# Transposes of normalised tiles and mixer tiles moved from TensorE to DMAs issued by SyncE, with the order of work rearranged, in a hybrid mLSTM and sparse-attention decoder layer

### Which function is being tuned?

```python
x = x + 0.5 * swiglu(rmsnorm(x, ffn1_norm), ffn1_w1, ffn1_w3, ffn1_w2)   # D = 1024, D_FF = 2816
h = rmsnorm(x, mix_norm)
x = x + hybrid_mixer(h, ...)                                             # below
x = x + 0.5 * swiglu(rmsnorm(x, ffn2_norm), ffn2_w1, ffn2_w3, ffn2_w2)
out = rmsnorm(x, final_norm)

def swiglu(x, w1, w3, w2):
    return (silu(x @ w1) * (x @ w3)) @ w2

def hybrid_mixer(h, ...):
    mq, mk, mv, mo, mi, mf, nq, kc, vc, ks, vs, kw, vw, ng = split(h @ w_in)
    mq, mk = split(silu(causal_conv(concat(mq, mk), conv_w)))
    hm = mlstm_chunkwise(mq, mk, mv, mi, mf)                  # 4 heads x 128
    hm = head_rmsnorm(hm, ml_gn) * sigmoid(mo)
    hn = native_sparse_attention(nq, kc, vc, ks, vs, kw, vw, ng, ...)   # compressed, selected, window
    return concat(hm, hn) @ w_out
```

### What was edited?

Every transpose on TensorE and every ScalarE copy behind it goes. A normalised tile is transposed from nh to hT or h2T by a DMA that SyncE issues when the tile is ready, and the square of the tile after next waits for that DMA. The mixer's output is transposed by the DMA that loads it, eight per block in place of four plain ones, and the output projection reads it from hT. In the order: the projections of kc and vc come ahead of nq, the compression is merged behind them, before the rest of the mixer, its weights are loaded in five pieces, and the state update of an mLSTM chunk is an item of its own (ls) behind the closing of the chunk. One wait for the store of gfs moves from the first tile of aT to the seventh (GFS_F).

```diff
-P_ENTRIES = ["mqA", "mvA", "mqB", "mvB", "mkA", "moA", "mkB", "moB", "nqA", "nqB", "kcvc", "kskw", "vt", "G"]
+P_ENTRIES = ["mqA", "mvA", "mqB", "mvB", "mkA", "moA", "mkB", "moB", "kcvc", "nqA", "nqB", "kskw", "vt", "G"]
...
-                    if grp == 0 and nm == "mq":
-                        put(0.45, "trm", k, 6)
...
-        for grp in range(4):
-            todo += [("pf", "nq", grp, 0), ("pf", "nq", grp, 1)]
-        for nm in ("kc", "vc", "ks", "kw"):
-            todo += [("pf", nm, 0, 0), ("pf", nm, 0, 1)]
+        todo = [("pf", nm, 0, tg) for nm in ("kc", "vc") for tg in range(2)]
+        todo += [("pf", "nq", grp, tg) for grp in range(4) for tg in range(2)]
+        todo += [("pf", nm, 0, tg) for nm in ("ks", "kw") for tg in range(2)]
...
-                if 0 <= t - 2 < 8:
-                    put(0.45, "tr", k + 1, t - 2)
...
+def compress_items(s):
+
+    out = []
+    if s == 0:
+        out.append((4, ("cb", s)))
+    for kvi in range(2):
+        out += [(4.5, ("ch", s, kvi, hc)) for hc in range(2)]
+        out.append((1.5, ("cw", s, kvi)))
+    return out
...
-        put(4, "lb", s, c)
+        put(2.5, "lb", s, c)
         put(1.5, "le", s, c)
+        if c < 15:
+            put(1.5, "ls", s, c)
...
-    e0 = before_us(dense, b1, 30.0)
+    e0 = before_us(dense, marks[("kv", 3)], 45.0)
...
-    order = plain[:u1] + [("cl", 0)] + plain[u1:b0]
-    order += merged(dense, b0, e0, mixer_items(0)) + [("wl", 4), ("cl", 1)] + plain[e0:b1]
-    order += merged(dense, b1, e1, mixer_items(1)) + plain[e1:]
+    order = []
+    at = 0
+    for n in range(5):
+        upto = marks[("uv", 1)] + 12 * n
+        order += plain[at:upto] + [("cl", 0, n)]
+        at = upto
+    order += plain[at:marks[("kv", 1)]]
+    order += merged(dense, marks[("kv", 1)], marks[("uv", 2)], compress_items(0))
+    order += merged(dense, marks[("uv", 2)], e0, mixer_items(0)) + [("wl", 4)]
+    at = e0
+    for n in range(5):
+        order += [("cl", 1, n)] + plain[at:at + 2]
+        at += 2
+    order += plain[at:marks[("kv", 3)]]
+    order += merged(dense, marks[("kv", 3)], marks[("in", 4)], compress_items(1))
+    order += merged(dense, marks[("in", 4)], e1, mixer_items(1)) + plain[e1:]
...
         if was[0] == "sq":
-            return nh[n % 2], (S("tr"), was[1:])
+            return nh[n % 2], (S(f"hTd{was[2] % 2}"), was[1:])
         if was[0] == "x1":
-            return nh[n % 2], (S("trm"), was[1:])
+            return nh[n % 2], (S(f"h2d{was[2] % 2}"), was[1:])
...
-            e.wait_ge(S("hTc"), k, 4 * tg + 3)
+            if fc == 0:
+                for t in (4 * tg + 2, 4 * tg + 3):
+                    e.wait_ge(S(f"hTd{t % 2}"), k, t)
...
-            e.wait_ge(S("h2c"), k, 4 * tg + 3)
+            if (name, grp) == ("mq", 0):
+                for t in (4 * tg + 2, 4 * tg + 3):
+                    e.wait_ge(S(f"h2d{t % 2}"), k, t)
...
         def wo(k, t):
-            e.wait_ge(S("mc"), k, t)
+            e.wait_ge(S(f"mt{t // 2}"), k, t // 2 * 2 + 1)
...
-                    ins = pe.matmul(bk[:, :], lhsT=stg[t % 4][:, kk * 128:(kk + 1) * 128],
+                    ins = pe.matmul(bk[:, :], lhsT=hT[:, t, kk, :],
...
-            if c < 15:
-                e.wait_ge(S("lkw"), s, c)
-                for pr in range(2):
-                    bk = mbank(("lst", s, c, pr), (S("lC"), s, c, pr))
...
+        def ls(s, c):
+            e.wait_ge(S("lkw"), s, c)
+            for pr in range(2):
+                bk = mbank(("lst", s, c, pr), (S("lC"), s, c, pr))
...
+        def norm_transposed(it):
+            kind, k, t = it
+            e.wait_ge(S("hn"), *it)
+            src = nh_of(it)[0]
+            if kind == "sq":
+                if k:
+                    e.wait_ge(S("v"), k - 1, 21, 1)
+                if BLK[k][0] == "f2":
+                    e.wait_ge(S("wo"), k, t, 1)
+                sp.dma_start_transpose(out=hT[:, t, :, :], in_=src[:]).then_inc(S(f"hTd{t % 2}").sem, S(f"hTd{t % 2}").mark16(k, t))
+            else:
+                if k:
+                    e.wait_ge(S("pf"), k - 1, "gi", 0, 1)
+                sp.dma_start_transpose(out=h2T[:, :, t * 128:(t + 1) * 128], in_=src[:]).then_inc(
+                    S(f"h2d{t % 2}").sem, S(f"h2d{t % 2}").mark16(k, t))
...
-            for n in range(4):
-                r0 = b * 1024 + n * 256
-                sp.dma_start(out=hT[:, 2 * n:2 * n + 2, :, :].rearrange("p t k i -> p t (k i)"),
-                             in_=mix_d[s][r0:r0 + 256, :].rearrange("(t p) c -> p t c", p=128)).then_inc(
-                                 S(f"mt{n}").sem, S(f"mt{n}").mark16(k))
+            for t in range(8):
+                r0 = b * 1024 + t * 128
+                sp.dma_start_transpose(out=hT[:, t, :, :], in_=mix_d[s][r0:r0 + 128, :]).then_inc(
+                    S(f"mt{t // 2}").sem, S(f"mt{t // 2}").mark16(k, t))
```

More of the change, by code:

```diff
@@ L134 @@
 NEGV = -1.0e6
-P_ENTRIES = ["mqA", "mvA", "mqB", "mvB", "mkA", "moA", "mkB", "moB", "nqA", "nqB", "kcvc", "kskw", "vt", "G"]
+GFS_F = 6
+P_ENTRIES = ["mqA", "mvA", "mqB", "mvB", "mkA", "moA", "mkB", "moB", "kcvc", "nqA", "nqB", "kskw", "vt", "G"]
 FM_OF = {("mq", 0): ("mqA", 0), ("mq", 1): ("mqA", 128), ("mq", 2): ("mqB", 0), ("mq", 3): ("mqB", 128),
@@ L210, in projections @@
                     put(1.73, "pt", k, vm, half, 2 * x)
-                    if grp == 0 and nm == "mq":
-                        put(0.45, "trm", k, 7)
                     put(1.73, "pt", k, vm, half, 2 * x + 1)
@@ L220, in projections @@
                         used_w("p", k, vm + "AB"[half])
-        todo = []
-        for grp in range(4):
-            todo += [("pf", "nq", grp, 0), ("pf", "nq", grp, 1)]
-        for nm in ("kc", "vc", "ks", "kw"):
-            todo += [("pf", nm, 0, 0), ("pf", nm, 0, 1)]
+        todo = [("pf", nm, 0, tg) for nm in ("kc", "vc") for tg in range(2)]
+        todo += [("pf", "nq", grp, tg) for grp in range(4) for tg in range(2)]
+        todo += [("pf", nm, 0, tg) for nm in ("ks", "kw") for tg in range(2)]
         todo += [("pt", "vt", 0, tp) for tp in range(4)]
@@ L235, in projections @@
                 used_w("p", k, ends[(it[1], it[2])])
+            if it == ("pf", "vc", 0, 1):
+                marks[("kv", k)] = len(out)
             if it == ("pt", "vt", 0, 3):
@@ L257, in dense_items @@
             for t in range(10):
-                if t >= 2:
-                    put(0.45, "tr", 0, t - 2)
                 if t < 8:
@@ L268, in dense_items @@
             for t in range(11):
-                if t < 8:
-                    put(0.45, "wt", k, t)
                 if t < 3:
@@ L274, in dense_items @@
                     put(3.46, "wo", k, t - 1)
-                if 3 <= t:
-                    put(0.45, "tr", k, t - 3)
                 if 1 <= t < 9:
@@ L297, in dense_items @@
                     if ff == "f1":
-                        if t >= 2:
-                            put(0.45, "trm", k, t - 2)
                         put(0, "x1", k, t)
@@ L361, in put @@
         out.append((cost, item))
[L363 to L370, removed]
     put(1, "ll", s)
@@ L470, in global_order @@
     dense, marks = dense_items()
-    u1 = marks[("uv", 1)]
-    b0 = marks[("uv", 2)]
-    b1 = marks[("in", 4)]
-    e0 = before_us(dense, b1, 30.0)
+    plain = [it for _, it in dense]
+    e0 = before_us(dense, marks[("kv", 3)], 45.0)
     e1 = before_us(dense, marks[("in", 6)], 30.0)
-    plain = [it for _, it in dense]
-    order = plain[:u1] + [("cl", 0)] + plain[u1:b0]
-    order += merged(dense, b0, e0, mixer_items(0)) + [("wl", 4), ("cl", 1)] + plain[e0:b1]
-    order += merged(dense, b1, e1, mixer_items(1)) + plain[e1:]
+    order = []
[14 more added lines that the diff above has]
+    order += merged(dense, marks[("in", 4)], e1, mixer_items(1)) + plain[e1:]
     return order
@@ L604, in write_program @@
     cacc = ar.alloc("cacc", [128, 1024], F32)
+    gfs_f = (ar.off - at_off) // 2048
+    assert gfs_f == GFS_F
     gfs = ar.alloc("gfs", [8, 1024], F32)
@@ L707, in mbank @@
             return t
[L709 to L718, removed]
         def u(k, fc, tg):
@@ L770, in pt @@
             e.wait_ge(S(f"wr{n % NW}"), n)
-            e.wait_ge(S("h2c"), k, 2 * tp + 1)
             bk = fbank(("pt", k, name, half, tp), (S("sgo" if name == "mo" else "pfA"), k, name, half, tp))
@@ L897, in lb @@
                 ins.then_inc(S("lo").sem, S("lo").mark(s, c, pr))
-            if c < 15:
-                e.wait_ge(S("lkw"), s, c)
-                for pr in range(2):
-                    bk = mbank(("lst", s, c, pr), (S("lC"), s, c, pr))
[L902 to L906, removed]
+        def ls(s, c):
+            e.wait_ge(S("lkw"), s, c)
+            for pr in range(2):
+                bk = mbank(("lst", s, c, pr), (S("lC"), s, c, pr))
+                for x in range(2):
+                    h = 2 * pr + x
+                    ins = pe.matmul(bk[:, x * 129:(x + 1) * 129], lhsT=ktl[c % 2][:, h, :], rhs=vp[c % 3][:, h, 0:129],
```

(41 more changed lines are left out.)

### Where does the old version spend its time?

The page is one execution under the profiler, slowest core; times in us unless marked ns, Lnnn a source line. Parts: engine busy times, 40 slices in busy tenths (PEclk is TensorE's granted clock), DMA queues, the critical chain, the costliest instruction groups (busy, mean ns, idle before and its releaser), DMA issues.

```text
span 3374.7 us, 58652 instructions; the slowest of 8 cores (3346.2 to 3374.7 us)
## 1 busy us (share of the span) xinstructions
PE 2984.7 (88%) x18839; PEld 1508.8 (45%) x19016; DVE 1597.0 (47%) x3163; ACT 1238.2 (37%) x2599; POOL 486.2 (14%) x987
## 2 busy tenths in 40 slices
PE   6998989988889889999896667888888989999999
PEld 3445534554444455444454333344444444444444
DVE  3346433554764663444552555444344335435445
ACT  3114401342233576344563322434643444113211
POOL 2001200110111222111211111111111111001000
PEclk9999999998999999999998888999999999999999
DMA  8447754853444643242548353424332216247342
GB/s 172 76 87 182 130 93 70 195 114 61 103 90 79 169 96 79 53 77 51 147 106 144 59 114 79 79 42 107 89 65 51 51 32 178 50 76 175 82 75 76
DMA packets 217511, 324.95 MB, mean 96 GB/s; under 512 B 57516, under 2 KB 133932, under 8 KB 217200
## 3 DMA queue, kind: packets, MB, share of 16 engines
q0 software_dynamic: 76928, 179.58, 32.9%
q1 hardware_dynamic: 140288, 141.61, 14.0%
HBM read 433.07 MB, written 67.63 MB: 148 GB/s over the span
## 4 chain that ended last, share of the span: by engine, by line
PE 72%; DVE 8%; DMA 7%; issue 6%; ACT 5%; POOL 1%; another core or an unknown queue 1%; DVEq 0%; SPq 0%; ACTq 0%; POOLq 0%
PE bank L727 17%; PE bank L736 16%; PE bank L747 16%; PE bank L762 5%; PE bank L956 4%; PE bank L975 3%; PE bank L776 3%; PE bank L803 3%; ACT ptn L1242 2%; DMA wr<-ffn_w 2%; PE bank L711 1%; DMA mq<-stg 1%; DMA xs<-x 1%; DMA k<-mk 1%; DVE xs L1333 1%
## 5 line engine op out<-in xcount | busy, mean ns | idle before, releaser
L736 PE MATMUL bank<-hT,wr 128*128 128x512 bf16 x2816 | 683.0, 387 | 23.8 <-DVE th L1308 23.8
L727 PE MATMUL bank<-hT,wr 128*128 128x512 bf16 x2816 | 684.5, 387 | 11.9 <-DMA wr<-ffn_w 10.2
L747 PE MATMUL bank<-w2b,aT 128*128 128x512 bf16 x2731 | 630.2, 387 | 16.4 <-DVE xs L1333 8.7
L1242 ACT ACTIVATE ptn<-bank 128x512 bf16<-128x512 f32 (+3 forms) x1088 | 469.1, 498 | 367.1 <-PE bank L956 316.7
L1074 ACT ACTIVATE th<-bank 128x512 f32<-128x512 f32 x352 | 209.9, 597 | 981.8 <-PE bank L727 981.5
L1308 DVE SCALAR_TENSOR_TENSOR th<-th,bank 128x512 f32<-128x512 f32 x352 | 241.9, 687 | 672.8 <-ACT th L1074 672.5
L747 PEld LDWEIGHTS bank<-w2b,aT 128*128 128x128 bf16 x2816 | 273.0, 99 | 338.6 <-issue 36.5
L736 PEld LDWEIGHTS bank<-hT,wr 128*128 128x128 bf16 x2816 | 269.3, 99 | 342.2 <-issue 51.4
L1333 DVE SCALAR_TENSOR_TENSOR xs<-bank,xs 128x512 f32<-128x512 f32 x384 | 263.1, 690 | 331.1 <-PE bank L747 328.7
L727 PEld LDWEIGHTS bank<-hT,wr 128*128 128x128 bf16 x2816 | 270.2, 99 | 333.7 <-issue 43.8
L1322 DVE TENSOR_TENSOR aT<-th,bank 128x512 bf16<-128x512 f32 x352 | 241.6, 686 | 198.4 <-PE bank L736 195.2
(11 more groups left out here) (181 smaller groups left out, 2445.5 us busy)
## 6 DMA issues: line engine op xcount, KB each, us to landing
wr<-ffn_w POOLq DMA_DIRECT2D x176, 512.0 KB, 5.5
xs<-x SPq DMA_DIRECT2D x64, 512.0 KB, 7.8
w2b<-ffn_w POOLq DMA_DIRECT2D x16, 2048.0 KB, 19.3
wr<-w_proj POOLq DMA_DIRECT2D x52, 512.0 KB, 5.8
x<-xs SPq DMA_DIRECT2D x32, 512.0 KB, 3.3
out<-xs SPq DMA_DIRECT2D x32, 512.0 KB, 7.0
w2b<-ffn_w POOLq DMA_DIRECT2D x8, 1536.0 KB, 11.5
hT<-mix SPq DMA_DIRECT2D x16, 512.0 KB, 7.1
```

The source lines that it names most:

```text
L727: ins = pe.matmul(bu[:, :].rearrange("p (t i) -> p t i", t=4), lhsT=wt[:, 0, kk, :], rhs=hT[:, 4 * tg:4 * tg + 4, kk, :], start=(kk == 0), ...
L736: ins = pe.matmul(bv[:, :].rearrange("p (t i) -> p t i", t=4), lhsT=wt[:, 1, kk, :], rhs=hT[:, 4 * tg:4 * tg + 4, kk, :], start=(kk == 0), ...
L747: ins = pe.matmul(by[:, :], lhsT=aT[:, f, t * 128:(t + 1) * 128], rhs=w2b[:, f, half * 512:(half + 1) * 512], start=(f == 0), stop=(f == l ...
L1242: act.activation(out=ptn[n % 3][:, half, c0:c1], in_=mbanks.get(("nqk", u, half))[:, c0:c1], func=AF.Exp, scale=SC_N).then_inc(S("nex").se ...
```

### How fast was the old version?

| | before |
|---|---|
| time, median of 3 (lowest to highest) | 3385.8 us (3375.4 to 3468.1) |
| profiled execution: its own time, span of the slowest core | 3376.3 us, 3374.7 us |
| spans of the eight cores | 3346.2 to 3374.7 us |
| mean granted TensorE clock of the slowest core | 0.963 of full speed |
| busy: TensorE, VectorE, ScalarE, GpSimd | 88%, 47%, 37%, 14% |
| chain that ended last: TensorE, VectorE, DMA, ScalarE | 72%, 8%, 7%, 5% |
| DMA queues, share of 16 engines: GpSimd's, SyncE's | 32.9%, 14.0% |

### Faster or slower?

The edit cost 3.2% of the run time.

The change made the kernel slower: 3500.8 us in the median (3465.9 to 3811.2) against 3381.1 us (3375.4 to 3468.1), a ratio of 1.0315 with the 95% interval from 1.023 to 1.040. The three times behind 1.0315 are 3465.9, 3498.0 and 3503.6 us; in the two longer ones two neighbouring cores end some 25 us after the other six. In the profiled run the eight cores took 3445.9 to 3501.6 us.

The account below looks back on a forecast made before the run. It took TensorE, busy for 88% of the span, to bound the kernel; some 140 us gained from transposes, waits and order, less 70 us given back, made 70 us gained: 3315 us, range 3235 to 3460 us.

Parts of the forecast that it names:

- 18.8 us of waits: TensorE's waits in front of the transposes for VectorE's normalised tile, 18.8 of 30.6 us, expected to leave its queue.
- the time given back: Costs of holding nh buffers until DMAs land: TensorE idle at block ends, ScalarE blocked in projections, later start; 70 us.
- landing time: A transposing DMA by SyncE beside other traffic: estimated 5 to 6 us, against 2.4 us at best for a plain one.
- No new clock loss: Beyond the 70 us given back, the forecast expected no further loss from the clock.
- What the order gains: Compression weight loads remove the 19.7 us wait; the moved state update perhaps half of 44.7 us for accumulators.
- What leaves TensorE: Transposes, 61.9 + 20.4 = 82 us busy, worth nearly their full time unless the new path makes TensorE wait.
- The ring of two nh buffers: Tiles pass every 4.5 us, against 2.6 us in the last FFN group and 3.5 us in the projections.
- The start: The kernel's start was expected to add 8 us to the time given back.
- 14 + 14 + 24 + 8: TensorE idle about 14 us at ends of blocks 0 and 1; ScalarE's square about 8 us for each of three blocks; start 8.
- The way to the other side: Transposing DMAs take 12 us or more, or hold SyncE's queue; near 3520 us; slower by over 2%: 0.27.
- 12 sets at 25 us: With slow transposing DMAs a tile passes every 8 us, and 12 sets of eight tiles lose some 25 us each.

Follow-up runs that it names:

- the two other edits: Changed kernel with large loads held behind the last transposes and the square's elementwise result written to hT or h2T: 3360.7 and 3365.7 us, no interval.

### Why was the prediction wrong?

The prediction was 3315 us: 140 us gained (82 us of transposes and 18.8 us of waits that leave TensorE, some 42 us by the order) less 70 us given back. Measured were 3501 us. The step that failed first of all is the time given back: it gave every transpose by DMA the same landing time, whatever else was in flight, and so missed the waits for the last transposes of a set; TensorE's idle time alone grew by 172 us. "No new clock loss" failed too, and the 82 us were too many.

- **What the order gains was right in its sum, partly by luck.** With the new order alone, and all transposes still on TensorE, the kernel took 3329.0 us, a ratio of 0.986 to the kernel before, or some 47 us. The wait of 19.7 us for compression weights went as forecast; the waits for the accumulators fell from 44.7 to 10.6 us, where half was expected; a new wait of 22.3 us for projection weights came; and TensorE's busy time on core 3 fell by 24 us for the same work.
- **What leaves TensorE was sized too large.** The forecast took the busy time of the transposes' rows, 82 us, as worth nearly its full time. These rows overlap with the matmuls behind them: a set of eight transposes is busy for 0.61 us, but the next matmul starts 0.45 us after it. Over 128 sets that is some 57 us.
- **Much of that was lost again by the clock.** On core 3, in the middle of the eight, TensorE is busy for 2977.2 us with the order alone and for 2954.4 us in the changed kernel, 23 us less where some 57 us were taken away. So the other matmuls take some 34 us longer, at a mean granted clock of 0.944 against 0.969. After a stall of 20.4 us the clock was 0.50, and after one of 33.7 us eight matmuls of 512 columns took 3.57 us in place of 1.89 us. The busy time multiplied with the part of the clock that was not granted, added up over stretches of 2 us, gives 100.8 us against 68.3, 33 us more.
- **The landing time was no worse than forecast in the median, and wrong where it mattered.** The forecast estimated 5 to 6 us; the medians are 3.4, 4.4 and 5.3 us by destination and source. But at the end of block 0 GpSimd issues the next 2 MB load just ahead of the last transpose, the one that TensorE waits for, and that transpose lands after 17.7 us. Holding the large loads until the last transposes had landed brought that down to 4.0 us and cut TensorE's waits for h2T, the transposed tiles of the projections, from 66.0 to 14.2 us. With the mixer loads moved away from the compression weights in the same run, it gave back 2.2 points, that is per cent of the time before (a ratio of 1.010 in place of 1.0315). This is the largest term that the sum lacked.
- **The ring of two nh buffers was a real cause, and about of the size forecast.** A normalised tile stays in one of these two buffers until its transpose has landed. The forecast had a tile pass every 4.5 us and gave the ring most of its 70 us. (The items that it names, with the start, add up to 14 + 14 + 24 + 8 = 60 us; the other 10 us are not itemised.) At the end of block 0 the last five transposes were issued 4.7 us apart in the mean. With the square's result written elsewhere, so that only VectorE's product waits for a buffer, the ratio fell from 1.0315 to 1.016, some 52 us (35 us from the shortest time of the changed kernel).
- **The start was put at 8 us and cost 33 us.** In block 0 the first group of the down projection starts at 129.8 us on core 3, against 96.7 us before: the first transpose, issued at 11 us, has not landed before 30 us, while the loads of x are in flight, and SyncE, which issues in order, brings the constants only after the eighth transpose. Issuing them after the second, with the two other edits in place, moved that group from 122.9 to 107.9 us on core 3, but the slowest core ended only 5 us earlier.
- **The way to the other side was half named.** It held that transposes land late or hold SyncE's queue, so that stores and loads come late, with 3520 us. (Its 12 sets at 25 us, less the 140 us gained, give 3546 us rather.) That is what happened, by a part of the transposes only: six of them took 29.4 us to issue beside the compression weights, and TensorE waited for 33.7 us behind the stores. It was given as the exception, with a chance of 0.27. That its time lies near the measured one is luck: the median landing was far below the 12 us that it assumed.

The main cause is thus the place of the transfer: a step between VectorE and TensorE, which took TensorE 0.45 us a tile, was put on the DMA engines that carry the weights, in an in-order queue that carries the stores. Against the order alone, TensorE on core 3 is idle for 510.5 us in place of 338.5, 172 us more, and takes some 34 us longer for the same matmuls, for some 57 us of transposes saved: 172 + 34 - 57 = 149 us, the difference of that core's two spans. Plain copies at the same places, which transpose nothing, still had a ratio of 1.019, so some three quarters of the 4.5 points lost to the DMAs are the detour, and about a quarter is the transposing transfer's own, with 271,104 packets in SyncE's queue against 183,040. How much of the detour is the shared DMA engines and how much the order of SyncE's queue, no run parts. With large loads held and the square's result elsewhere the kernel took 3361 and 3366 us, so 3.45 of the 4.5 points came back. The point that is left, 35 us, is the start by the traces: in the mean of the eight cores the first down projection begins 34 us later than with the order alone, and what follows takes as long (3224 against 3221 us). Even then the transposes by DMA gain nothing for the 57 us that they take off TensorE.

### What carries over to other kernels?

Before a step between two engines is moved to a DMA, look in the trace at which transfers are in flight when the last one of a set is issued, and price that one, not the median: here it was 17.7 against 4.4 us. Take what leaves an engine from where the next instruction starts, not from the busy time of a row: here 0.45 against 0.61 us a set. Count a TensorE stall twice, once as idle and once as the slow clock after it, and ask which buffer is now held through the landing and what else waits in the issuing engine's order. A gain of order can hide in the same change, so the parts are best timed apart: here one gained 1.4% and the other lost 4.5 points.

### What did the runs show of the hardware?

Beside large loads SyncE's issue of a transposing DMA is itself slow: six took 29.4 us to issue where one alone takes 1.2 us, and eight plain copies at the same place took 6.0 us. The landing beside a 2 MB load was late for both: 17.6 us for a transpose into h2T and 17.0 us for a plain copy, with a median of 4.4 us each. The 128 transposing DMAs went out in 88,064 packets more than plain ones of the same bytes, 32 of which went in pieces of 256 bytes themselves. Two neighbouring cores of the profiled run were granted a clock of about 0.81, between the levels of 0.50 and 1.00, for some 150 us in which TensorE was never idle, while the other six had 1.00; the runs do not tell why.
